# Ordering both mixer passes of a hybrid encoder block by runs of one engine, with pooled PSUM banks

### What does this kernel compute?

```python
def reference(x, ...):
    h = _rmsnorm(x, norm1_g[l])
    p = h @ w_in[l]
    (gq, gk, gv, gz, ga, gb, mq, mk, mv, mo, mi, mf) = jnp.split(p, offsets, axis=-1)
    y_a = _gdn_group(...)      # conv, gated delta rule, chunks of 64, forward + backward scans
    y_b = _mlstm_group(...)    # matrix memory with a max stabiliser, forward + backward scans
    x = x + jnp.concatenate([y_a, y_b], -1) @ w_out[l]
    x = x + _peer(_rmsnorm(x, norm2_g[l]), ...)   # top 16 of 128^2 experts, 8 heads, tables U and V
    return _rmsnorm(x, normf_g)
```

### What was edited?

Four things change.

1. `schedule` cuts each step into runs of consecutive instructions of one engine, and orders those runs. With no weights given, it takes the run that can start first in the model (plus a small term for running ahead, minus a small one for a long path behind it). The distance it may run ahead is counted in steps. A DMA is modelled at 12 us in place of 5 us (2 us in path lengths).
2. PSUM banks are no longer fixed by rings: a step names its banks in the order in which it asks for them, and the scheduler binds each to the bank of all eight that is free first. A bank goes back when its last user has been issued.
3. The hand-placed order of `zpass` is given to the same scheduler.
4. The table conversion is cut from 32 DMAs of 2048 KB to 64 of 1024 KB, placed four to an iteration; `xt` becomes one buffer for each stream, and both streams load the tokens of iteration j+3 in iteration j. To make room, `kw` has one buffer, and it is written later.

```diff
-def schedule(P, steps, banks, window, lam, tail):
+def schedule(P, steps, banks, window, lam, tail, WT):
...
+        while a < len(ops):
+            b = a + 1
+            while b < len(ops) and ops[b][1] == ops[a][1]:
+                b += 1
+            units.append((si, a, b, ops[a:b], log))
+            a = b
...
+    LAT = 12.0
...
-    WT = {"pe": 1.0, "act": 0.5, "dve": 0.35, "pool": 0.1, "sp": 0.0}
...
-        return idle
+        return t - sum([o[5] for o in ops]) if WT is None else idle
+
+    def may_start(i):
+        if not allocs[i]:
+            return True
+        if len(free) < len(allocs[i]):
+            return False
+        for k in allocs[i]:
+            for u in touch[k]:
+                for p_ in preds[u]:
+                    if not done[p_] and units[p_][0] != units[i][0]:
+                        return False
+        return True
...
-            if i > low + window:
+            lag = units[i][0] - units[low][0]
+            if lag > window or not may_start(i):
                 continue
-            s = run(recs[i], False) + lam * (i - low) - tail * length[i]
+            if allocs[i]:
+                free.sort(key=ready_at)
+                for k, b in zip(allocs[i], free):
+                    bankof[k] = id(b)
+            s = run(units[i][3], False) + lam * lag - tail * length[i]
...
-    CH = 8192
+    CH = 4096
...
+        O.dma((cvb[which][cix], d_[:, cix * CH:(cix + 1) * CH]), s_[:, cix * CH:(cix + 1) * CH], eng="pool", dbuf=b_)
...
     def bank(who):
+        if P.cap is not None:
+            return P.next_bank(banks)
...
-    xt = P.sb("xt", [128, 8, 132], F32)
+    xts = {"X": P.sb("xtX", [128, 8, 132], F32), "Y": P.sb("xtY", [128, 8, 132], F32)}
...
-        f.kw = [P.sb("kw%s%d" % (n, i), [128, nd, 4, 128], BF16) for i in range(2)]
+        f.kw = [P.sb("kw" + n, [128, nd, 4, 128], BF16)] * 2
...
-        L += [(0.1, scale(kw, f.mkt, 3))]
...
-        return L, [(0.1, scale(kdec, f.ktok, 2))]
+        return L, [(0.1, scale(kdec, f.ktok, 2)), (0.1, scale(kw, f.mkt, 3))]
...
-        if phase2 and j >= 0 and conv_i < n_conv:
-            steps.append(lambda c_=conv_i: conv_chunk(c_)); conv_i += 1
         items = []
+        if phase2 and j >= 0:
+            for q in range(2):
+                for w_ in range(2):
+                    items.append((0.1 + 0.5 * q + 0.25 * w_, 9, 0, lambda c_=conv_i, w_=w_: conv_chunk(c_, w_)))
+                conv_i += 1
...
-            place(items, Ay[0:1], 0.05, 0.06, 4)
             place(items, Ay[1:], 0.22, 0.28, 4)
             if j + 3 < nM:
                 nx = front(FX, xs[j + 3], j + 3)[0][0:1]
                 place(items, nx, 0.30, 0.31, 4)
+                place(items, front(FY, ys[j + 3], j + 3)[0][0:1], 0.32, 0.33, 4)
...
-    schedule(P, steps, banks, 300, 0.03, 0.05)
+    schedule(P, steps, banks, 300, 0.015, 0.005, None)
...
-            for it in items:
-                it[3]()
+            zsteps += [it[3] for it in items]
+        schedule(P, zsteps, banks, 3000, 0.03, 0.005, None)
```

More of the change, by code:

```diff
@@ L32, in __init__ @@
         self.cap = None
+        self.bset = None
+        self.blog = []
     def _arena(self):
@@ L76, in ps, with next_bank @@
         return Buf(name, t)
+    def next_bank(self, banks):
+        if self.bset is None:
+            self.blog.append(Buf("bank_", banks[0].t))
+            return self.blog[-1]
+        return self.bset.pop(0)
     def view(self, name, t):
@@ L326 @@
 ACT_SET = {AF.Exp: "e", AF.Ln: "e", AF.Silu: "s", AF.Tanh: "s"}
-def schedule(P, steps, banks, window, lam, tail):
-    isbank = {id(b) for b in banks}
-    recs = []
-    for fn in steps:
+def schedule(P, steps, banks, window, lam, tail, WT):
+    units, made = [], []
+    for si, fn in enumerate(steps):
         P.cap = []
-        fn()
-        recs.append(P.cap)
+        P.blog = []
+        P.bset = None
+        fn()
+        ops, log = P.cap, P.blog
+        made.append([id(b) for b in log])
+        a = 0
+        while a < len(ops):
[4 more added lines that the diff above has]
+            a = b
     P.cap = None
-    n = len(recs)
+    n = len(units)
     preds = [set() for _ in range(n)]
     lw, rd = {}, {}
-    for i, ops in enumerate(recs):
-        R, W = {}, {}
+    keep = []
+    for i, (si, a, b, ops, log) in enumerate(units):
+        R, W = set(), set()
         for kind, eng, fn, reads, writes, cost, extra in ops:
[L345 to L351, removed]
+            keep.append((reads, writes))
+            R |= {id(x) for x in reads}
+            W |= {id(x) for x in writes}
+        for k in R | W:
             if k in lw:
@@ L354, in schedule @@
         for k in W:
-            if k in lw:
-                preds[i].add(lw[k])
             preds[i] |= rd.get(k, set())
@@ L360, in schedule @@
             rd[k] = set()
-        for k in R:
-            if k not in W:
-                rd.setdefault(k, set()).add(i)
+        for k in R - W:
+            rd.setdefault(k, set()).add(i)
         preds[i].discard(i)
@@ L369, in schedule @@
             succ[k].append(i)
+    touch = {}
+    bankof = {}
+    for s_ in made:
+        for k in s_:
+            touch[k] = []
+    allocs = [[] for _ in range(n)]
+    for i, (si, a, b, ops, log) in enumerate(units):
+        for kind, eng, fn, reads, writes, cost, extra in ops:
+            for x in list(reads) + list(writes):
+                k = id(x)
+                if k in touch and (not touch[k] or touch[k][-1] != i):
+                    if not touch[k]:
+                        allocs[i].append(k)
+                    touch[k].append(i)
+    LAT = 12.0
     length = [0.0] * n
     for i in range(n - 1, -1, -1):
-        length[i] = sum(o[5] if o[0] == "op" else 2.0 for o in recs[i]) + max([length[k] for k in succ[i]], default=0.0)
+        length[i] = sum(o[5] if o[0] == "op" else LAT for o in units[i][3]) + max([length[k] for k in succ[i]], default=0.0)
     te = {e: 0.0 for e in ENGS}
@@ L375, in schedule, with ready_at @@
     table = ["e"]
-    WT = {"pe": 1.0, "act": 0.5, "dve": 0.35, "pool": 0.1, "sp": 0.0}
+    free = list(banks)
+    held = {}
+    users = {k: len(v) for k, v in touch.items()}
+    done = [False] * n
+    def ready_at(b):
+        k = id(b)
+        return max([tw[k][1] if k in tw else 0.0] + list(tr.get(k, {}).values()))
     def run(ops, commit):
-        t = dict(te)
-        w = {}
-        r = {}
+        t = te[ops[0][1]]
+        eng = ops[0][1]
+        w, r = {}, {}
         tab = table[0]
         idle = 0.0
-        for kind, eng, fn, reads, writes, cost, extra in ops:
+        for kind, _, fn, reads, writes, cost, extra in ops:
             s = 0.0
             for b in reads:
-                k = id(b)
-                x = w.get(k, tw.get(k))
+                x = tw.get(bankof.get(id(b), id(b)))
                 if x is not None and x[0] != eng:
@@ L391, in run @@
             for b in writes:
-                k = id(b)
-                x = w.get(k, tw.get(k))
+                k = bankof.get(id(b), id(b))
+                x = tw.get(k)
                 if x is not None and x[0] != eng:
                     s = max(s, x[1] + 0.08)
-                for e2, x2 in (list(tr.get(k, {}).items()) if k not in w else []) + list(r.get(k, {}).items()):
+                for e2, x2 in tr.get(k, {}).items():
                     if e2 != eng:
                         s = max(s, x2 + 0.08)
-            if s > t[eng]:
-                idle += (s - t[eng]) * WT[eng]
-                t[eng] = s
+            if s > t:
+                idle += (s - t) * (WT[eng] if WT is not None else 1.0)
+                t = s
             c = cost
@@ L406, in run @@
                 idle += 0.9
[L407 to L414, removed]
+            t += c if kind == "op" else 0.06
+            f = t + (0.12 if kind == "op" else LAT)
+            if commit:
+                for b in writes:
+                    k = bankof.get(id(b), id(b))
+                    w[k] = (eng if kind == "op" else "dma", f)
+                    r.pop(k, None)
+                for b in reads:
+                    k = bankof.get(id(b), id(b))
+                    r.setdefault(k, {})[eng if kind == "op" else "dma"] = f
         if commit:
-            for e in ENGS:
-                te[e] = t[e]
+            te[eng] = t
             for k, x in w.items():
@@ L425, in run @@
             table[0] = tab
-        return idle
+        return t - sum([o[5] for o in ops]) if WT is None else idle
[10 more added lines that the diff above has]
+        return True
     ready = [i for i in range(n) if left[i] == 0]
-    done = [False] * n
     low = 0
-    order = []
+    count = 0
     while ready:
@@ L441, in schedule @@
         i = best[1]
-        run(recs[i], True)
+        si, a, b_, ops, log = units[i]
+        if allocs[i]:
+            free.sort(key=ready_at)
+            for k in allocs[i]:
+                b = free.pop(0)
+                bankof[k] = id(b)
+                held[k] = b
```

(43 more changed lines are left out.)

### Where does the old version spend its time?

One profiled execution on the slowest core, in us unless ns is written; L12 is line 12 of the kernel. 1 busy time (PEld: TensorE's weight loads), 2 busy tenths in 40 slices (PEclk: granted clock), 3 DMA queues, 4 the chain that ended last, 5 costly groups with the idle time before them and its releaser, 6 DMA issues.

```text
span 4633.3 us, 101063 instructions; the slowest of 8 cores (4574.7 to 4633.3 us)
## 1 busy us (share of the span) xinstructions
PE 3621.3 (78%) x37872; PEld 2667.5 (58%) x37872; DVE 3179.9 (69%) x11718; ACT 1639.3 (35%) x3448; POOL 1273.2 (27%) x1428
## 2 busy tenths in 40 slices
PE   2888666768676865366665699898999999998999
PEld 2666555556555644255554466675666666665666
DVE  4677555556555654356666999889988899989900
ACT  1444333334343432133233334343434333343422
POOL 1322122222222211100000244334443344334433
PEclk9888787788787877587787799999999999999999
DMA  5114444643363436533322388887888888887897
GB/s 98 33 33 65 65 65 64 84 81 70 60 105 60 75 56 111 144 129 126 114 100 101 121 292 283 274 282 261 293 278 275 274 285 286 274 284 261 275 313 261
DMA packets 256840, 777.19 MB, mean 168 GB/s; under 512 B 30192, under 2 KB 91888, under 8 KB 248048
## 3 DMA queue, kind: packets, MB, share of 16 engines
q1 hardware_dynamic: 247152, 688.88, 45.0%
q0 software_dynamic: 9216, 81.86, 13.6%
HBM read 786.66 MB, written 132.94 MB: 198 GB/s over the span
## 4 chain that ended last, share of the span: by engine, by line
PE 55%; DVE 27%; DMA 9%; ACT 4%; issue 4%; POOL 1%; SPq 0%; another core or an unknown queue 0%; DVEq 0%; POOLq 0%; ACTq 0%
PE p_bank L235 54%; DVE arena L292 11%; DVE arena L270 6%; DMA arena<-xT 6%; DVE arena L282 4%; DVE arena L296 2%; ACT arena L258 2%; ACT arena L264 2%; DMA arena<-wq 1%; PE p_bank L240 1%; DMA arena<-w_in_fm 1%; POOL arena L270 1%; DVE arena L1511 1%; DVE arena L1509 1%; ACT L258 1%
## 5 line engine op out<-in xcount | busy, mean ns | idle before, releaser
L235 PE MATMUL p_bank<-arena 64*64 64x64 f32 (+12 forms) x37248 | 3550.4, 270 | 902.2 <-DVE arena L270 392.8
L235 PEld LDWEIGHTS p_bank<-arena 128*128 128x128 bf16 (+5 forms) x37248 | 2604.6, 123 | 1839.7 <-issue 1110.9
L282 DVE TENSOR_SCALAR arena<-arena 128x128 bf16<-128x128 bf16 (+3 forms) x4482 | 1157.7, 336 | 163.4 <-ACT arena L264 76.1
L1668 POOL TENSOR_TENSOR arena<-arena 128x256 bf16<-128x256 bf16 x1024 | 820.1, 803 | 1334.2 <-ACT arena L258 1332.5
L258 ACT ACTIVATE arena<-p_bank 128x256 bf16<-128x256 f32 (+4 forms) x1200 | 452.0, 378 | 1315.9 <-PE p_bank L235 1311.9
L270 POOL TENSOR_TENSOR arena<-arena 128x512 f32<-128x512 f32 (+4 forms) x288 | 382.7, 1345 | 1696.6 <-DVE arena L270 686.7
L270 DVE TENSOR_TENSOR arena<-arena,p_bank 128x512 f32<-128x512 f32 (+4 forms) x352 | 211.9, 610 | 545.6 <-PE p_bank L235 531.9
L264 ACT COPY arena<-p_bank 128x512 f32<-128x512 f32 (+6 forms) x816 | 408.8, 527 | 406.1 <-PE p_bank L235 351.4
L292 DVE SCALAR_TENSOR_TENSOR arena<-arena 128x128 f32<-128x128 f32 (+6 forms) x1570 | 482.5, 365 | 86.5 <-ACT arena L258 35.1
L258 ACT ACTIVATE arena<-arena 128x512 f32<-128x512 f32 (+11 forms) x465 | 205.9, 449 | 641.2 <-DVE arena L270 274.8
L264 ACT CAST arena<-p_bank 128x512 bf16<-128x512 f32 (+1 forms) x640 | 371.9, 581 | 139.5 <-PE p_bank L235 115.3
(11 more groups left out here) (25 smaller groups left out, 440.7 us busy)
## 6 DMA issues: line engine op xcount, KB each, us to landing
arena<-UT_bf SPq DMA_DIRECT2D x512, 512.0 KB, 5.3
arena<-V_bf SPq DMA_DIRECT2D x512, 512.0 KB, 4.8
UT_bf<-UT POOLq DMA_DIRECT2D x16, 2048.0 KB, 24.7
V_bf<-Vt POOLq DMA_DIRECT2D x16, 2048.0 KB, 37.5
arena<-xT SPq DMA_DIRECT2D x32, 528.0 KB, 5.6
sc_scr<-arena SPq DMA_DIRECT2D x16, 1024.0 KB, 4.8
arena<-sc_scr SPq DMA_DIRECT2D x16, 1024.0 KB, 9.4
zb_scr<-arena SPq DMA_DIRECT2D x96, 128.0 KB, 3.9
```

Source lines behind the costliest of these rows:

```text
L235: self.P.op("pe", lambda e: e.matmul(o, lhsT=l, rhs=r, start=start, stop=stop), reads=_bufs(lhsT, rhs), writes=_bufs(out), cost=max(0.06, ...
L282: self.P.op(eng, lambda e: e.tensor_scalar(out=o, in0=x, scalar1=v1, scalar2=v2, op0=op0, op1=op1, **kw), reads=rd, writes=wr, cost=0.14 + ...
L1668: e.tensor_tensor(out=o, in0=x, in1=y, op=ALU.mult), reads=[ab, Gm[63], Gm[m]], writes=[ga])
```

### How long did it take before?

| | before |
|---|---|
| time, median of 3 runs | 4659.56 us |
| profiled execution, its own time / span of the slowest core | 4634.94 us / 4633.3 us |
| spans of the 8 cores | 4574.7 to 4633.3 us |
| TensorE busy (matmul) | 3621.3 us, 78% |
| VectorE busy | 3179.9 us, 69% |
| ScalarE busy | 1639.3 us, 35% |
| GpSimd busy | 1273.2 us, 27% |
| mean granted TensorE clock | 0.877 |
| chain of waits | TensorE 55%, VectorE 27%, DMA 9%, ScalarE 4% |

### What happened to the run time?

Change in run time: -12.2%.

The changed kernel took 0.8785 of the time of before (95% interval 0.8683 to 0.8888). The profiled execution took 4077.70 us against 4634.94 us: 557 us less.

The account below looks back on a forecast made before the run. No engine was full in pass one; matmuls idled behind VectorE and ScalarE work that itself waited, the largest single cause being token loads. 4660 - 220 - 90 - 50 + 60 = 4360 us, range 4200 to 4550 us.

Parts of the forecast that it names:

- 90 us for ordering in pass one: Pass one: finer order and eight freely bound banks fill a third of about 275 us idle time left, 90 us.
- 50 us in pass two: Pass two: TensorE idle 244.0 us behind VectorE; ordering by the scheduler may give 50 us.
- The token loads, 220 us: Pass one: loading an iteration ahead and halving conversion pieces removes most of ScalarE's 258.6 us token waits, about 220 us.
- The 60 us taken off for overlap: Whole sum: the waits taken away overlap other waits, so 60 us of the gain is taken off.
- The clock, counted as nothing: Pass one: denser matmuls may raise the granted clock from 0.82; nothing counted for it.
- The rival: Pass one: greedy rule delays recurrence and chunk inverse behind VectorE filler, 10% longer, near 4720 us; slower by over 1%: 0.05.
- The loop: Expert loop from 2600 us: TensorE busy 948.99 of 1000 us at clock 0.97, not touched by the change.

### Why was the prediction right and wrong?

The kernel became 557 us faster in the profiled execution (4634.94 to 4077.70 us; ratio 0.8785, 0.8683 to 0.8888), where 4360 us, 300 us less than before, had been forecast. The side was right, the size was not. Pass one, which scans and projects the tiles, gave 373 us of it (its end moved from 1848 to 1475 us) and pass two, the forward scan of the own tiles with the output projection, 180 us (657 to 477 us).

**The main cause.** The order: both passes sorted by earliest start (the rule) in runs of consecutive instructions of one engine (the cut), where in pass one whole steps, which hold instructions of several engines, had been sorted by the idle time they make, and pass two had been ordered by hand. With whole steps and the old rule (with its weights and modelled transfer time) in place of both, and everything else of the change kept, the kernel's span was 4467.1 us against 4075.8 us; pass one ended 179 us later and pass two took 208 us more. In pass one it is not separable into the cut and the rule: each alone moved the end by 3 and 12 us, which is within the noise. In pass two the cut alone brought 145 us and the rule alone 88. Given alone to the kernel before, the order took it to 0.9376 of its time, and pass two from 657 to 480 us, nearly its whole gain, but it ended pass one only 84 us earlier.

**The step that failed: 90 us for ordering in pass one and 50 us in pass two.** The prediction took a third of the idle time left to TensorE in pass one as what a finer order and freely bound PSUM banks (the memory that TensorE writes its results to) could fill, and a fifth in pass two for the order. Measured with the rest of the change in, the order alone is 179 us in pass one and, against the hand order of pass two, 177 to 180 us (657 us to 480 us with the order alone, to 477 us with all). Free banks, put into the same 90 us, are 86 to 116 us by themselves. With the loads mended alone pass one ended at 1770 us, so order and banks together took 295 us more, where 90 had been forecast. The "third" rested on no row, and its base was mixed: 220 us of ScalarE's waits for tokens were taken from 495 us of TensorE's idle time. The 50 us rested on two rows: TensorE idle for 244.0 us "behind VectorE", and VectorE busy 209.79 of 300 us in the later part of pass two. Both were misread. The 244.0 us are TensorE's whole idle time from 1960 to 2600 us, of which 149.1 + 63.6 = 212.7 us lay behind VectorE. And VectorE's 209.79 of 300 us hold the first 95 us of the expert loop, which begins at 2505 us (the third busy time of each row is VectorE's):

```profile
2300.00:2505.00 205.00, 128.58 (x1393) 109.12 (x1392) 114.88 (x354) 64.25 (x130) 9.46 (x5) 0.82 0.27 94
2505.00:2600.00 95.00, 35.57 (x244) 21.17 (x244) 94.91 (x493) 35.14 (x60) 0.00 (x0) 0.50 0.21 78
```

So VectorE was busy 56% of the part that belongs to pass two (114.88 of 205 us), not 70%. In the whole of pass two TensorE was busy 59% and VectorE 55% (384.37 and 362.31 of 657 us), so neither set the time, and the stretch shrank until VectorE was busy 76% (361.13 of 477 us).

**The token loads, 220 us.** The forecast read the slow token loads as queueing behind the 2 MB conversions, and that was right: a load issued 3 us after a pair of them landed after 34.4 us and one without them after 4.2 us; waits on tokens fell from 258.6 to 49.3 us. The value was wrong. Early loads and smaller conversions given alone to the kernel before brought 78 us, and taking them out of the changed kernel cost 109 us. The 60 us taken off for overlap was the right correction and too small: with the loads mended in the old order, the waits of VectorE's L270 on TensorE rose from 172.7 to 299.3 us in pass one. A wait's sum, even one on the chain of waits, is what may be won, not what will be.

**The clock, counted as nothing.** The matmuls of pass one were busy 1212 us at a granted clock of 0.82 and 1145 us at 0.91, and those of pass two 384 us at 0.77 and 348 us at 0.84: 67 + 36 = 103 us less busy time, which the forecast had put at nothing. It is no term beside the others: each of the times told here holds its own share of it, and no run shows how much of the 103 us shortened the kernel. The mean lies between the two levels, 1.2 and 2.4 GHz, and rose from before to after with TensorE's busy share, from 71% to 86% in pass one. The Trainium skill names the mechanism (TensorE: Matmul & The Clock Gate, "Part 1: The HAM clock gate"): "the default state is throttled, and activity releases the throttle." These two traces agree with it; the busy share of a whole stretch doesn't fix the clock, though (80% busy at 0.81 in one kernel, below).

**The rival.** The forecast feared that a greedy rule, which takes whatever can start first, would let filler hold up the recurrences, for 4720 us. No kernel with that rule came near it: the slowest, on whole steps, took 4398.60 us. The 4720 us didn't follow from their own terms either: 10% of a pass one of 1848 us is 185 us, which wouldn't have used up the 220 us it was to eat.

**The loop** over the expert tables stayed as forecast, 2128 and 2124 us.

Why the rule needs the cut is argued, not shown. A likely reading: a whole step places its TensorE, VectorE and ScalarE instructions at once, so its first start says little about when its last engine is held up. A run of one engine is scored by its modelled end less its own work, which counts its start and every wait inside it.

### What carries over to other kernels?

Where no engine is near full in a stretch and many independent chains run in it (here the busiest was busy 71% of pass one and 59% of pass two), ask how far the busiest engine could be filled (here to 86% and 76%) before taking a share of the waits; these are two stretches of one kernel, not a rule tested elsewhere. Order runs of one engine by earliest start: in pass one neither the runs nor the rule gave anything without the other. The granted clock may add to it where gaps close. Waits on loads, on banks and on other engines cover for each other: here mending the loads alone gave 78 us, the order alone 84 us in pass one, and all together, banks too, 373 us, so a part tried alone and found poor isn't thereby useless. Look where a new order puts small loads: one issued about 1 us behind a pair of bulk conversions landed after some 30 us or more here. Issue loads that are needed soon an iteration ahead; whether the halved conversions helped beside that, no run tells.

### What did the runs show of the hardware?

A 528 KB token load took 34.4 us to land beside two conversions of 2048 KB in flight, and 4.2 us without them, though they were issued on different queues; in the kernel with the order alone, 12 such loads issued 0.7 to 1.4 us behind a pair landed after 29.8 to 42.6 us.

TensorE's busy time for nearly the same matmuls fell by 67 us in pass one where they stood closer together, with the granted clock at 0.91 in place of 0.82. But TensorE's busy share alone doesn't tell the clock: with whole steps and the new rule it was busy 80% of pass one at a granted clock of 0.81, no higher than the kernel before at 71%, and the changed kernel with late loads and big conversions was also busy 80% (1154.72 of 1434 us), at 0.88 (the same view as the stretches above; pass one and two of the first, pass one of the second):

```profile
150.00:1666.00 1516.00, 1213.31 (x19124) 956.62 (x19121) 1017.08 (x3231) 710.13 (x1387) 368.19 (x360) 0.81 0.40 74
1666.00:2262.00 596.00, 370.06 (x3974) 294.11 (x3974) 363.02 (x1161) 192.09 (x374) 38.36 (x32) 0.77 0.45 128
...
150.00:1584.00 1434.00, 1154.72 (x19086) 918.03 (x19084) 1033.49 (x3235) 648.33 (x1345) 396.01 (x335) 0.88 0.43 78
```

Their idle times in pass one were 303 and 279 us, that of the kernel before 486 us. A slow clock makes the same matmuls busy for longer, so the share rises by itself; how the gaps are spread may matter too, and no run isolates that.

Some VectorE instructions grew longer when only the loads were mended. In pass one, 1176 multiplies by a scalar and a tensor on 128x128 elements, with no operand in PSUM, took 389 ns each in place of 349, 46.9 us more in all; that is the whole rise of VectorE's busy time there, from 999.39 to 1045.01 us. The 256 of the same size with an operand in PSUM took 343 ns both times. So part of the waiting saved came back as busy time; what slowed them was not tested.
